# A hybrid decoder layer on one core: first weight transfers, a second root and half tiles in the opening, and three moves later on

**Profile.** How to read it: one execution, slowest core, us unless ns; L and a number is a source line. 1 busy time by engine, 2 the same in 40 slices (tenths; PEclk the granted TensorE clock), 3 DMA queues, 4 the chain that set the end, 5 groups by cost and what they waited for, 6 DMA issues and landing times.

```text
span 1189.4 us, 21914 instructions
## 1 busy us (share of the span) xinstructions
PE 1166.2 (98%) x9159; PEld 1109.2 (93%) x9159; DVE 617.8 (52%) x1182; ACT 448.7 (38%) x791; POOL 572.1 (48%) x276
## 2 busy tenths in 40 slices
PE   8999999999999999999999999999999999999995
PEld 6999996558999999999999999999999999999995
DVE  6500006999999975999997215344252543010014
ACT  5323236773224343333333324342424353232332
POOL 2444545331434333333536468576757385455451
PEclk9999999999999999999999999999999999999998
DMA  8234346561242222232342435354444426423213
GB/s 286 73 116 141 106 136 235 180 228 37 72 143 72 71 73 76 83 86 78 90 110 72 109 98 153 84 160 112 131 118 123 137 72 242 127 79 95 81 35 144
DMA packets 153399, 138.64 MB, mean 117 GB/s; under 512 B 4709, under 2 KB 145365, under 8 KB 151893
## 3 DMA queue, kind: packets, MB, share of 16 engines
q1 hardware_dynamic: 145222, 110.98, 31.4%
q0 software_dynamic: 6976, 22.03, 5.5%
q10 hardware_dynamic: 1120, 4.46, 1.0%
HBM read 127.08 MB, written 10.34 MB: 116 GB/s over the span
## 4 chain that ended last, share of the span: by engine, by line
PE 91%; DVE 3%; issue 2%; ACT 1%; POOL 1%; DMA 1%; DVEq 0%
PE bank L1547 24%; PE bank L1548 24%; PE bank L1552 24%; PE bank L1569 7%; PE bank L1683 3%; PE bank L1805 2%; PE bank L1787 1%; PE bank L1716 1%; POOL kg L967 1%; DMA kg<-in_cache_k,rowu 1%; PE bank L1726 1%; PE bank L1574 1%; PE bank L1962 1%; DVE sp__103 L1428 1%; PE bank L1957 1%
## 5 line engine op out<-in xcount | busy, mean ns | idle before, releaser
L1547 PE MATMUL bank<-Hh,Wh 128*128 128x264 f32 (+2 forms) x2432 | 631.3, 292 | 0.0
L1548 PE MATMUL bank<-Hl,Wh 128*128 128x264 f32 (+2 forms) x2432 | 623.0, 289 | 0.0
L894 POOL TENSOR_TENSOR Wl<-Wraw,Wh 128x2048 fp32r<-128x2048 f32 x84 | 386.8, 4605 | 446.0 <-ACT Wh L516 435.7
L1547 PEld LDWEIGHTS bank<-Hh,Wh 128*128 128x128 f32 x2432 | 458.0, 188 | 4.8 <-issue 3.8
L1548 PEld LDWEIGHTS bank<-Hl,Wh 128*128 128x128 f32 x2432 | 458.0, 188 | 2.3 <-issue 1.9
L1552 PE MATMUL bank<-Hh,Wl 128*128 128x264 f32 (+2 forms) x2432 | 355.9, 289 | 0.0
L1552 PEld LDWEIGHTS bank<-Hh,Wl 128*128 128x128 f32 x2432 | 324.2, 188 | 0.0
L516 ACT ACTIVATE Wh<-Wraw 128x2048 fp32r<-128x2048 f32 x83 | 158.5, 1911 | 359.0 <-PE bank L1552 358.8
L1480 DVE TENSOR_TENSOR Y<-Y,bank 128x512 f32 (+1 forms) x16 | 10.4, 685 | 159.9 <-PE bank L1569 159.9
L1149 DVE COPY QS<-mix 128x128 f32<-128x128 f32 x1 | 0.3, 276 | 138.1 <-ACT mix L547 138.1
L949 POOL DMA_INDIRECT kx<-in_cache_kidx,pidx x32 | 30.3, 947 | 33.2 <-PE bank L1569 27.4
(11 more groups left out here) (281 smaller groups left out, 1206.5 us busy)
## 6 DMA issues: line engine op xcount, KB each, us to landing
Wraw<-in_w_in SPq DMA_DIRECT2D x36, 1024.0 KB, 5.2
Wraw<-in_w_in SPq DMA_DIRECT2D x64, 512.0 KB, 5.1
Wraw<-in_w_out SPq DMA_DIRECT2D x16, 1024.0 KB, 5.4
XT<-in_x_prompt ACTq DMA_DIRECT2D x4, 1024.0 KB, 8.8
sp__103<-in_state_ret SPq DMA_DIRECT2D x8, 512.0 KB, 4.1
out<-sp__103 SPq DMA_DIRECT2D x8, 512.0 KB, 5.0
Y<-in_x_prompt SPq DMA_DIRECT2D x1, 4096.0 KB
out<-Y SPq DMA_DIRECT2D x2, 1024.0 KB
```

The source lines that it names most:

```text
L894: nc.gpsimd.tensor_tensor(Wl[:, a, :, :], Wraw[:, a, :, :], Wh[:, a, :, :].bitcast(F32), ALU.subtract).then_inc(w_lo, 1)
L1547: mm(bank[i][:, 0:w], wh, Hh[:, kk, s], start=(a == 0 and k == 0), stop=False)
L1548: mm(bank[i][:, 0:w], wh, Hl[:, kk, s], start=False, stop=False)
```

**Starting point.**

- median of 3 runs: 1193.26 us
- the profiled execution's own time: 1191.26 us
- its span in the profile: 1189.4 us
- TensorE busy: 1166.2 us (98%)
- VectorE busy: 617.8 us (52%)
- GpSimd busy: 572.1 us (48%)
- ScalarE busy: 448.7 us (38%)
- chain that ended last: PE 91%, DVE 3%, issue 2%, ACT 1%, POOL 1%, DMA 1%
- TensorE busy in the first 33 us: 27.63 us, 32 filler turns among it
- granted TensorE clock, first 60 us: 1.00 in every stretch

**Reference program.**

```python
def project(x, g_norm, w_in, pos):
    z = rmsnorm(x, g_norm) @ w_in          # 2048 -> 8848 columns
    ...                                    # split into q, k, v, gate of retention; q, k, v, gate of attention; q, k, w of the indexer

# head group A: retention in chunks of 128 tokens, 8 heads, group norm, SiLU gate
# head group B: the indexer scores all keys, the best (128 of the prompt, 256 of a sample) are attended
def indexer_select(q_i, w_i, k_i_all, q_pos, n_sel):
    rel = relu(einsum('bqhd,bsd->bqhs', q_i, k_i_all))
    score = einsum('bqh,bqhs->bqs', w_i, rel)
    ...
    _, idx = top_k(score, n_sel)

hp = hp + merge_heads(o_r, g_r, o_a, g_a, ret_norm_g, w_out)
y_prompt = rmsnorm(hp, final_norm_g)       # the samples go the same way
```

**Patch.** Opening: ScalarE's first instruction is now a square root of one element; the first weights are issued by ScalarE between the second and the third tile, not by SyncE; the root of tile 1 is started by ScalarE and VectorE (square root, reciprocal) and refined by GpSimd in two steps; the root of tile 3 moves from VectorE to GpSimd; tiles 0 and 1 are scaled in halves; the weights are split ahead of tile 0's high parts; the squares of tile 2 and of the samples move behind tile 1's high parts; VectorE takes the low parts in the order 0, 1, 4, 2, 3, 5, 6, 7; filler turns drop from 32 to 14; and the first half of the key columns is multiplied ahead of the samples' sum, which was ahead of both halves. Later: key group 63 is turned ahead of two row products, and the selected keys are turned after the first part of the chunk's second half, not ahead of it.

```diff
--- before.py
+++ after.py
@@ -230,6 +230,8 @@
         GROUPS = {0: (0, 1, 2, 3), 1: (4, 5, 6, 7), QT: (8,), 2: (9, 10, 11, 12), 3: (13, 14, 15, 16)}
         TURN_BANK = (4, 5, 6, 7, 0, 1, 2, 3, 4, 5, 6, 7, 4, 5, 6, 7, 4)
 
+        LOW_FIRST = (0, 1, 4, 2, 3, 5, 6, 7)
+
         def turned_tile(v):
 
             if v == 8:
@@ -243,7 +245,7 @@
 
         s_const = sem("s_const"); s_ident = sem("s_ident"); s_gin = sem("s_gin"); s_ptab = sem("s_ptab")
         x_in = [sem(f"x_in{i}") for i in range(5)]
+        ...; root_1 = sem("square_root_of_tile_1"); inv_1 = sem("start_value_of_tile_1"); ...
         x_sq = sem("x_sq"); st4_set = sem("st4_set"); g_tr = sem("g_tr"); g_row = sem("gain_row_in"); ones_set = sem("ones_set"); g_mm = sem("gain_rows_mm"); x_norm = sem("x_norm"); x_tr = sem("x_tr")
         h_hi = sem("h_hi"); h_lo = sem("h_lo")
         w_in_sem = [sem("w_landed0"), sem("w_landed1")]
@@ -389,10 +391,7 @@
             sp.dma_start(gs0[:, :], norm_g[0].rearrange("(k c) -> k c", k=KT).unsqueeze(1).to_broadcast([KT, NS, P])
                          ).then_inc(gs_in, 16)
             sp.dma_start(xs0[:, :], x_sample[:, 0, :].rearrange("b (k c) -> k b c", k=KT)).then_inc(x_in[QT], 16)
-            sp.wait_ge(x_in[1], 16)
-            weights(0, 0)
-            weights(0, 1)
-            sp.wait_ge(x_in[3], 16)
+            sp.wait_ge(x_in[2], 16)
             sp.dma_start(ptb[:, :, :].rearrange("p b j -> p (b j)"),
                          page_table.rearrange("b j -> (b j)").partition_broadcast(P)).then_inc(s_ptab, 16)
             sp.dma_start(rot[:, :, :], c_rot).then_inc(s_const, 16)
@@ -610,18 +609,29 @@
 
                 act.dma_start(XT[:, i, :], x_prompt[0, P * i:P * i + P, :]).then_inc(x_in[i], 16)
 
+            def first_weights(a):
+
+                (dst, c, m), = pieces(0)
+                act.dma_start(Wraw[:, a, :, dst:dst + m], wiv[:, KC * a:KC * a + KC, c:c + m]).then_inc(w_in_sem[a], 16)
+
+            act.wait_ge(ones_set, 1)
+            nc.scalar.activation(st4[0:1, 50:51], ones[0:1, 0:1], ACT.Sqrt)
             rows_in(0)
             rows_in(1)
+            first_weights(0)
+            first_weights(1)
+            squares(0, 0, 0)
             rows_in(2)
             rows_in(3)
-            squares(0, 0, 0)
             squares(1, 1, 1)
-            squares(2, 3, 2)
-            squares(QT, 2, 3)
-            high(0)
+            act.wait_ge(x_sq, 2)
+            nc.scalar.activation(st4[:, 49:50], st4[:, 1:2], ACT.Sqrt, bias=st4[:, 48:49], scale=1.0 / DM).then_inc(root_1, 1)
             hi(0, 0)
             hi(0, 1)
+            high(0)
             high(1)
+            squares(QT, 2, 2)
+            squares(2, 3, 3)
             squares(3, 4, 4)
             high(QT)
             high(2)
@@ -707,8 +717,10 @@
                 for u in range(4 * G + 4, 4 * G + 7):
                     if u < 64:
                         keys_out(u)
+                if G == 14:
+                    keys_out(63)
                 relu_group(G)
-                if G < 15:
+                if G < 14:
                     keys_out(4 * G + 7)
             relu_group(16)
 
@@ -924,6 +936,18 @@
 
             pool.wait_ge(x_sq, 1)
             norm_root(0, 1)
+            x, y, z = st4[:, 1:2], st4[:, 49:50], xs2[:, 2:3]
+            pool.wait_ge(root_1, 1)
+            link(nc.gpsimd.tensor_scalar(x, x, 1.0 / DM, EPS, ALU.mult, ALU.add))
+            pool.wait_ge(inv_1, 1)
+            for step in range(2):
+                link(nc.gpsimd.tensor_tensor(z, y, y, ALU.mult))
+                link(nc.gpsimd.tensor_tensor(z, z, x, ALU.mult))
+                link(nc.gpsimd.tensor_scalar(z, z, -0.5, 1.5, ALU.mult, ALU.add))
+                if step == 0:
+                    link(nc.gpsimd.tensor_tensor(y, z, y, ALU.mult))
+                else:
+                    nc.gpsimd.tensor_tensor(x, z, y, ALU.mult).then_inc(rstd, 1)
             pool.wait_ge(g_mm, 4)
             for a in range(2):
                 pool.wait_ge(w_hi, a + 1)
@@ -931,7 +955,9 @@
                 nc.gpsimd.tensor_tensor(W0l[:, k, :], Wraw[:, a, :, 0:P], W0h[:, k, 0:P].bitcast(F32), ALU.subtract)
                 nc.gpsimd.tensor_tensor(W0h[:, k, P + NIH:P + 2 * NIH], Wraw[:, a, :, P:P + NIH],
                                         W0h[:, k, P:P + NIH].bitcast(F32), ALU.subtract).then_inc(w_lo, 1)
-            pool.wait_ge(x_norm, 5)
+            pool.wait_ge(x_sq, 5)
+            norm_root(4, 5)
+            pool.wait_ge(x_norm, 7)
             lo_loop(1, 9)
             lo(9, 0)
 
@@ -1080,10 +1106,15 @@
                         link(ins)
 
 
-            def scale(i, done):
+            def scale(i, done, halves=False):
 
                 if done:
                     dve.wait_ge(rstd, done)
+                if halves:
+                    for m in (slice(0, DM // 2), slice(DM // 2, DM)):
+                        v_.scalar_tensor_tensor(XT[:, i, m], XT[:, i, m], st4[:, COLUMN[i]:COLUMN[i] + 1], gb[:, m],
+                                                ALU.mult, ALU.mult).then_inc(x_norm, 1)
+                    return
                 if i == QT:
                     v_.scalar_tensor_tensor(xs0[:, :], xs0[:, :], st4[:, 2:3], gs0[:, :], ALU.mult, ALU.mult).then_inc(x_norm, 1)
                     return
@@ -1091,41 +1122,46 @@
                 v_.scalar_tensor_tensor(XT[:, i, :], XT[:, i, :], st4[:, c:c + 1], gb[:, :],
                                         ALU.mult, ALU.mult).then_inc(x_norm, 1)
 
-            def low(i):
-
-                for g, v in enumerate(GROUPS[i]):
+            def low(i, which=None):
+
+                for v in which or GROUPS[i]:
+                    g = GROUPS[i].index(v)
                     dve.wait_ge(h_hi, v + 1)
                     v_.tensor_tensor(h_tile(Hl, i, g), turned_tile(v), h_tile(Hh, i, g).bitcast(F32),
                                      ALU.subtract).then_inc(h_lo, 1)
 
             v_.memset(ysq[:, :, :], 0.0)
+            v_.memset(st4[:, 48:49], EPS)
             v_.memset(ones[:, :], 1.0).then_inc(ones_set, 1)
 
             for i in range(4):
                 dve.wait_ge(g_mm, i + 1)
                 v_.tensor_copy(gb[:, 512 * i:512 * i + 512], bank[i][:, :]).then_inc(gb_copied, 1)
+                if i == 0:
+                    dve.wait_ge(s_ident, 16)
+                    link(v_.tensor_reduce(same8[:, :], ident[:, :].rearrange("p (k b) -> p b k", k=KT), AXX, ALU.add))
+                if i == 1:
+                    v_.tensor_copy(same[:, :, :], same8[:, :].unsqueeze(1).to_broadcast([P, KT, NS])).then_inc(same_ready, 1)
             dve.wait_ge(g_tr, 1)
             link(v_.tensor_copy(gains_T[:, :], bank[7][:, 0:KT + NH]))
+            dve.wait_ge(root_1, 1)
+            v_.reciprocal(st4[:, 49:50], st4[:, 49:50]).then_inc(inv_1, 1)
             dve.wait_ge(gb_copied, 4)
-            scale(0, 1)
-            dve.wait_ge(x_sq, 2)
-            link(v_.tensor_scalar(st4[:, 1:2], st4[:, 1:2], 1.0 / DM, EPS, ALU.mult, ALU.add))
-            rsqrt(st4[:, 1:2])
-            scale(1, 0)
-            dve.wait_ge(s_ident, 16)
-            link(v_.tensor_reduce(same8[:, :], ident[:, :].rearrange("p (k b) -> p b k", k=KT), AXX, ALU.add))
-            v_.tensor_copy(same[:, :, :], same8[:, :].unsqueeze(1).to_broadcast([P, KT, NS])).then_inc(same_ready, 1)
-            low(0)
-            low(1)
-            dve.wait_ge(x_sq, 5)
-            v_.tensor_scalar(st4[:, 3:5], st4[:, 3:5], 1.0 / DM, EPS, ALU.mult, ALU.add)
+            scale(0, 1, halves=True)
+            scale(1, 2, halves=True)
+            low(0, LOW_FIRST[0:2])
+            low(1, LOW_FIRST[2:3])
+            low(0, LOW_FIRST[3:5])
+            low(1, LOW_FIRST[5:8])
+            dve.wait_ge(x_sq, 4)
+            v_.tensor_scalar(st4[:, 3:4], st4[:, 3:4], 1.0 / DM, EPS, ALU.mult, ALU.add)
             dve.wait_ge(sum_mm, 1)
             link(v_.tensor_scalar(st4[:, 2:3], bank[7][:, 0:1], 1.0 / DM, EPS, ALU.mult, ALU.add))
-            rsqrt(st4[:, 2:5])
+            rsqrt(st4[:, 2:4])
             dve.wait_ge(gs_in, 16)
             scale(QT, 0)
             scale(2, 0)
-            scale(3, 0)
+            scale(3, 3)
             low(QT)
             low(2)
             low(3)
@@ -1582,12 +1618,14 @@
 
                 pe.wait_ge(x_norm, done)
                 if i == QT:
-                    pe.wait_ge(h_lo, 1)
+                    pe.wait_ge(h_lo, 2)
                     turn(bank[TURN_BANK[8]][:, 0:P], xs0[:, :]).then_inc(x_tr, 1)
                     return
                 for g, v in enumerate(GROUPS[i]):
+                    if v in (2, 6):
+                        pe.wait_ge(x_norm, done + 1)
                     if v >= 9:
-                        pe.wait_ge(h_lo, 9 if v == 12 else v - 7 if v < 12 else v - 3)
+                        pe.wait_ge(h_lo, 9 if v == 12 else LOW_FIRST.index(v - 8) + 1 if v < 12 else v - 3)
                     for k in range(4):
                         c = P * (4 * g + k)
```

(40 more changed lines are left out.)

**Effect.** The edit hardly moved the run time (+0.18%).

The changed kernel takes 1195.17 us (median of 13 runs, 1193.59 to 1196.30) against 1193.26 us before (13 runs, 1190.97 to 1193.50). The ratio is 1.0018, 95% interval [1.0010, 1.0025]: slower by 0.18%, outside the forecast range of 1187.4 to 1191.7 us and on the other side.

The account below looks back on a forecast made before the run. TensorE, busy 98% of the span, was taken as the bound, so only its gaps could pay: 2.5 + 0.6 + 0.8 = 3.9 us off, 1193.26 to 1189.3 us. The range was 1187.4 to 1191.7 us.

Parts of the forecast that it names:

- The selected keys: TensorE's four waits for VectorE's mended gathered keys, covered behind one part of a chunk: 2.5 us off.
- Key group 63: TensorE's 0.7 us wait for this group's copy, filled by two row products: 0.6 us off.
- The opening: Start of the kernel up to chunk 1: VectorE's last scaling ends near 30.6, 0.8 us off.
- These two terms: In the opening: tile 1's high parts end near 19.7, and tile 3's root on GpSimd takes 3.8 us.
- The first step: Opening: table load of 1.28 us ahead of the first transfer, tile 0 about 1.5 us later, scaling starting near 13.
- this way to the other side: Later first tile shifts everything, opening loses 4 us or more, about 1194.3 us; slower by over 0.2% had chance 0.06.

**Why the prediction was wrong.**

The forecast was 1189.3 us (the sum comes to 1189.36), as three terms off 1193.26: 2.5 us for the gathered keys of the selected rows, turned behind a part of a weight chunk instead of ahead of it, 0.6 us for key group 63, turned ahead of two products instead of behind them, and 0.8 us for the opening. Measured: 1195.17 us.

**The main cause.** The new opening costs 5.2 us: with the two later moves alone the kernel took 1189.94 us. It costs this because the squares and roots of the last tiles come late on one chain. Tile 1 is late, since GpSimd and VectorE get in each other's way; ScalarE squares the samples, tile 2 and tile 3 only behind tile 1's high parts; GpSimd takes 5.7 us for tile 3's root; and behind the 4.1 us that TensorE waits for it, its granted clock falls (0.78 and 0.66 in the two stretches behind the wait). Single edits to the changed kernel, each measured: squares of samples and tile 2 ahead of tile 1's high parts, 4.2 us off; GpSimd's subtraction made to wait for the scaling, 3.5 us off; tile 3's root back on VectorE, 2.5 us off; filler turns in the gap and elsewhere, 2.1 us off. They overlap: three of them together (squares, subtraction, and fillers with 8 in the gap instead of 28) gave 5.6 us, not 9.8.

**The selected keys: right.** The step was that one part of a chunk covers the wait, and that the low weights are there in time. Both hold in the trace: no wait for the keys is left, and 2.8 us comes back in the part of the span with these turns. One size was off without consequence: the low weights were wanted 1.5 us earlier than before, not 2.6, and had been ready for 2.7 us (722.65 against 725.36).

**Key group 63: right.** 0.6 us was put down, 0.75 us came back between the end of the opening and the first matmul behind the 64 key groups. Together the two were 3.1 us in the forecast and 3.1 us in the medians of the kernel with the later moves alone (1193.00 to 1189.94).

**The opening: the step that failed.** The forecast had VectorE's last scaling, on which TensorE's way out of the opening hangs, end near 30.6, for a gain of 0.8 us; it ended at 36.6, and the opening lost 5.2 us. It said that weights are split early, "so tile 1's high parts should end near 19.7", and that tile 3's root on GpSimd "takes 3.8 us". The high parts ended at 23.9, 4.2 us later, and the root took 5.7 us, 1.9 us longer. These two terms make up the 6.0 us by which the last scaling ended late; the path through tile 1's high parts, the squares, the root and the scaling was the one forecast. The first step was off on the other side: the table load was to make tile 0 land about 1.5 us later and its scaling start near 13, but the transfer was issued during the load, 0.35 us later than before, and the scaling began at 12.29, 0.64 us later. Three things were missing:

- Durations were taken from rows where the other engine was idle. GpSimd's operation on one element per partition takes 0.19 us alone, and took 1.08, 1.12 and 2.18 us while VectorE scaled a tile; the first two make tile 1's root 1.8 us later, the third tile 3's root 2.0 us. VectorE's scaling of a half tile takes 1.24 us alone, and the first half of tile 1 with GpSimd's subtraction over it ended near 19.9, 3.4 us after its start. With the subtraction made to wait, the two halves took 2.48 us instead of 4.74. In the kernel before, the second root was on VectorE itself and the subtraction ran beside VectorE's low parts, so neither collision was there to be read. That the scaling is slow for the subtraction is shown by the kernel in which the subtraction waits; that GpSimd's small operations are slow for the scaling is read from three places of the trace, and no run took it away alone.
- The squares behind tile 1's high parts were in the forecast, with tile 3's root behind them, but this place was not seen as a risk: all that delays tile 1 is handed on in full to tile 3's root. They came 4 us later than forecast, behind a late tile 1, while ScalarE had been idle for 2.7 us ahead of tile 1's high parts. With the samples' and tile 2's squares put there, the kernel was 4.2 us faster.
- The clock had no term. It was read as 1.00 in every stretch and left at that, although the change took filler turns out and could open a gap. From tile 2's last turn to chunk 1 the same work took 14.50 us instead of 12.86; with filler turns in the gap it took 12.86 again. How long TensorE waits does not settle it: behind a wait of 2.20 us the work took 12.88 us, behind one of 2.50 us it took 14.55, and behind two of 1.93 and 0.76 us the clock read 0.62 and 0.81.

The forecast did name this way to the other side: the later first tile shifts everything, squares and root of tile 3 end last, the opening loses 4 us or more, about 1194.3 us. The end of that chain is what happened (5.2 us), but its beginning is not: the first tile's scaling was only 0.64 us later. It was given a chance of 0.06, too little for a chain through three engines whose every link had been moved.

The Trainium skill bears on the first point: "SBUF — State Buffer", section "SBUF: two separate sides", says that a VectorE instruction with two SBUF inputs and a GpSimd instruction that reads SBUF hold their common port pair in turn, each for its whole length. The trace agrees: GpSimd's subtraction ran from 16.42 to 18.77, and VectorE's half tile, started at 16.50, ended about 1.1 us behind 18.77, near its length alone (1.24); VectorE's low parts, with one input in PSUM, kept their 0.61 us each beside GpSimd's subtraction in the kernel before.

What stays open: whether the second root on ScalarE and GpSimd, or scaling in halves, gains anything by itself was not tried; with three of the opening's faults mended the kernel is level with the old opening (1189.57 and 1189.94 us), but the wait that mends the collision made TensorE idle 1.92 us for GpSimd's low weights. Nor was VectorE's order tried: while it idled 3.10 us for tile 3's root, the samples' high part had been ready since 31.05, and TensorE was waiting for the samples' low part, which stands behind tile 3's scaling in the list. What the lower clock in 21 to 25 us (0.63) costs by itself was not measured either.

**What to carry to other kernels.**

Where work moves from VectorE to GpSimd, price each operation by what the other engine does at that moment: two scaling halves took 4.74 us with a subtraction over them and 2.48 without. Where work moves back in an engine's list, ask what it will now wait for and what hangs on its result, not only how long it is; 4.2 us hung on the place of the samples' and tile 2's squares, about 2.5 us of work. And where a change may make TensorE wait for some microseconds, allow for the price of a lower clock behind the wait, here 1.64 us.

**What the runs showed of the hardware.**

- One more wait made the kernel faster by 3.5 us, as it kept a 2.35 us subtraction on GpSimd off a scaling on VectorE.
- GpSimd's operation on one element per partition, 0.19 us alone, took 2.18 us when it fell into VectorE's scaling of a whole tile (2.34 us, 28.80 to 31.14), and ended at 31.20.
- The granted clock of 1.00 in the first stretches is not what the work ran at. Before the change 20 filler turns took 4.53 us, 0.23 us each, and the next 12 took 1.47 us, 0.12 us each: about half rate and full rate, both with 1.00 beside them.

```profile
10.16 4.53 PE L1569 MATMUL bank<-ident 128*128 128x128 f32 x20
...
17.05 1.47 PE L1569 MATMUL bank<-ident 128*128 128x128 f32 x12
```

- Fillers helped where they stood in the gap: 32 of them ahead of the earlier one left the clock at 0.60 in 21 to 25 us, and 28 in the later gap kept it at 1.00. The Trainium skill, "TensorE: Matmul & The Clock Gate", section "Part 1: The HAM clock gate", has two clock levels for TensorE, 1.2 and 2.4 GHz, and the two rates of the filler turns agree with it.
- The load of ScalarE's table did not hold up its transfers: the first was issued at 1.10 us, while the load ran from 0.76 to 2.04.
- Some transfer issues on ScalarE's queue took 2.75 us instead of 0.45 (the second half of the first weights at 2.50 us, and tile 2 at 6.36 us), after two tiles had been issued ahead of them. Tile 2 landed at about 15.5 us instead of 11.6, but its squares stood later in any case.
